# The projection's last tile in matmuls of 512 and 8 columns

**Trace summary.** How to read it: one execution, slowest core, us unless ns; L and a number is a source line. 1 busy time by engine, 2 the same in 40 slices (tenths; PEclk the granted TensorE clock), 3 DMA queues, 4 the chain that set the end, 5 groups by cost and what they waited for, 6 DMA issues and landing times. The chain is left out here.

```text
span 3182.3 us, 56354 instructions
## 1 busy us (share of the span) xinstructions
PE 2915.3 (92%) x22142; PEld 2598.7 (82%) x22142; DVE 1364.8 (43%) x2212; ACT 716.9 (23%) x1082; POOL 131.8 (4%) x150
## 2 busy tenths in 40 slices
PE   7699999999995879998988886996999999999897
PEld 4499999999994459997544565996999999999897
DVE  1422242212242537777661567435433433443434
ACT  2211222111220212221000455223222222221222
POOL 0000031000041000000000000000000000000000
PEclk8799999999997999998996898998999999999898
DMA  9766666776655653333889535431333333333421
GB/s 334 232 189 196 191 212 213 217 221 200 207 173 151 173 163 106 106 108 100 276 260 348 163 120 178 134 90 46 100 104 93 97 95 99 99 92 106 120 81 54
DMA packets 594874, 496.87 MB, mean 156 GB/s; under 512 B 37148, under 2 KB 515885, under 8 KB 593885
## 3 DMA queue, kind: packets, MB, share of 16 engines
q1 hardware_dynamic: 527912, 408.44, 43.6%
q10 hardware_dynamic: 58992, 60.59, 5.8%
q0 software_dynamic: 7840, 26.10, 2.1%
HBM read 460.02 MB, written 48.70 MB: 160 GB/s over the span
## 5 line engine op out<-in xcount | busy, mean ns | idle before, releaser
L146 PE MATMUL psum<-h_high,w_high 128*128 128x260 f32 x4992 | 1009.2, 283 | 21.6 <-DVE w_low L133 21.6
L146 PE MATMUL psum<-h_high,w_low 128*128 128x260 f32 x4992 | 1006.9, 283 | 0.0
L146 PE MATMUL psum<-h_low,w_high 128*128 128x260 f32 x4992 | 1005.2, 283 | 0.0
L146 PEld LDWEIGHTS psum<-h_high,w_high 128*128 128x128 f32 x4992 | 770.4, 189 | 35.9 <-issue 30.1
L146 PEld LDWEIGHTS psum<-h_high,w_low 128*128 128x128 f32 x4992 | 770.7, 189 | 0.0
L146 PEld LDWEIGHTS psum<-h_low,w_high 128*128 128x128 f32 x4992 | 768.9, 189 | 0.0
L133 DVE TENSOR_TENSOR w_low<-w,w_high 128x2048 fp32r<-128x2048 f32 x162 | 371.5, 2294 | 552.3 <-ACT w_high L128 552.3
L128 ACT ACTIVATE w_high<-w 128x2048 fp32r<-128x2048 f32 x162 | 309.1, 1909 | 465.5 <-PE psum L146 361.1
L628 DVE COPY pj_out<-psum 128x260 f32<-128x260 f32 x66 | 28.3, 429 | 382.7 <-PE psum L146 382.7
L576 ACT ACTIVATE pj_out<-psum 128x260 f32<-128x260 f32 x66 | 25.6, 388 | 585.4 <-PE psum L146 585.4
L1047 PE MATMUL psum<-w,cz_xt 128*128 128x256 f32 x512 | 134.5, 404 | 0.0
(11 more groups left out here) (333 smaller groups left out, 2678.2 us busy)
## 6 DMA issues: line engine op xcount, KB each, us to landing
w<-in_w_ada SPq DMA_DIRECT2D x96, 1024.0 KB, 7.8
w<-in_w_in_att SPq DMA_DIRECT2D x65, 1024.0 KB, 11.6
w<-in_w_in_conv SPq DMA_DIRECT2D x64, 1024.0 KB, 6.3
proj<-pj_out POOLq DMA_DIRECT2D x66, 260.0 KB, 4.7
cz_pg<-in_cache_nsa_cmp_k SPq DMA_DIRECT2D x128, 128.0 KB, 2.1
cz_pg<-in_cache_nsa_cmp_v SPq DMA_DIRECT2D x128, 128.0 KB, 2.2
w<-in_w_out_att SPq DMA_DIRECT2D x16, 1024.0 KB, 6.8
w<-in_w_out_conv SPq DMA_DIRECT2D x16, 1024.0 KB, 6.0
```

Of the source, the lines that this page charges most:

```text
L146: mm = pe.matmul(k.psum[:, banks + hf, 0:HC], w[:, kt, :], x[:, kt, hf * HC:(hf + 1) * HC], start=(kt == 0 and m == 0), stop=(kt == KT - 1 ...
```

**Timings so far.**

- time, median of 3 runs: 3191.79 us (3190.94 to 3193.51)
- time of the profiled execution: 3183.96 us
- its span: 3182.3 us
- mean granted clock of TensorE: 0.949
- TensorE matmul busy: 2915.3 us (92%)
- VectorE busy: 1364.8 us (43%)
- ScalarE busy: 716.9 us (23%)
- projection, first to last of its PSUM copies: 144.7 to 975 us

**Computes.**

```python
def att_project(h, w_in):
    b, t, _ = h.shape
    proj = h @ w_in
    parts = []
    start = 0
    for size in ATT_SPLIT:
        parts.append(proj[..., start:start + size])
        start += size
    ...
```

**Modification.** Tiles 0 to 64 are as before. For tile 65, a new function `matmuls_wide` takes the 520 columns as 512 (the prompt) and 8 (the samples): first all 48 matmuls of 512 columns into the first bank, then all 48 of 8 columns into the second. Each matmul still loads its own weights. The semaphore that tells the copies that the tile is finished is still raised by the last matmul. ScalarE now copies 512 columns of this tile, and VectorE the other 8. (In the copies of both engines, `last` is set for tile 65 alone.)

```diff
--- before.py
+++ after.py
@@ -146,6 +146,17 @@
                     mm = pe.matmul(k.psum[:, banks + hf, 0:HC], w[:, kt, :], x[:, kt, hf * HC:(hf + 1) * HC], start=(kt == 0 and m == 0), stop=(kt == KT - 1 and m == 2))
         mm.then_inc(self.used, 1)
 
+    def matmuls_wide(self, pe, s, banks):
+
+        k, n = self.k, self.entry(s)
+        pe.wait_ge(k.w_free[n % 4], n // 4 + 1)
+        wh, wl = (t[:, s % 2, :].rearrange("p (a n) -> p a n", n=P) for t in (k.wh, k.wl))
+        for bank, cols in ((banks, slice(0, T)), (banks + 1, slice(T, TC))):
+            for kt in range(KT):
+                for m, (w, x) in enumerate(((wh, k.hh), (wh, k.hl), (wl, k.hh))):
+                    mm = pe.matmul(k.psum[:, bank, 0:cols.stop - cols.start], w[:, kt, :], x[:, kt, cols], start=(kt == 0 and m == 0), stop=(kt == KT - 1 and m == 2))
+        mm.then_inc(self.used, 1)
+
 
     def pair(self, pe, s, banks, ready):
 
@@ -538,10 +549,13 @@
                 pe.sem_inc(kept_v, 2)
                 pe.sem_inc(sp_.used, 2)
 
-                def tile(t, j):
+                def tile(t, j, wide=False):
                     pe.wait_ge(kept_a, j * 4 + (t + 1))
                     pe.wait_ge(kept_v, j * 4 + (t + 1))
-                    sp_.matmuls(pe, t, j, t % 2 * 2)
+                    if wide:
+                        sp_.matmuls_wide(pe, t, t % 2 * 2)
+                    else:
+                        sp_.matmuls(pe, t, j, t % 2 * 2)
 
                 def body(j, seg):
                     first = seg[0]
@@ -562,7 +576,7 @@
                 rounds(pe, body, (1, bias))
                 ada.turn(pe, 15)
                 tile(64, 0)
-                tile(65, 0)
+                tile(65, 0, wide=True)
 
             @block.scalar
             def _(act):
@@ -573,7 +587,8 @@
                     act.wait_ge(sp_.used, j * 4 + (t + 3))
                     if not first:
                         act.wait_ge(stored[t % 4], j * 16 + 16 * (t // 4))
-                    nc.scalar.activation(out[:, t % 4, 0:HC], ps[:, t % 2 * 2, 0:HC], ACT.Copy).then_inc(kept_a, 1)
+                    n = T if last else HC
+                    nc.scalar.activation(out[:, t % 4, 0:n], ps[:, t % 2 * 2, 0:n], ACT.Copy).then_inc(kept_a, 1)
 
                 def exp_gate(t, j):
                     n = gate(t // 4, t % 4)
@@ -625,7 +640,8 @@
                     dve.wait_ge(sp_.used, j * 4 + (t + 3))
                     if not first:
                         dve.wait_ge(stored[t % 4], j * 16 + 16 * (t // 4))
-                    dve.tensor_copy(out[:, t % 4, HC:TC], ps[:, t % 2 * 2 + 1, 0:HC]).then_inc(kept_v, 1)
+                    n = T if last else HC
+                    dve.tensor_copy(out[:, t % 4, n:TC], ps[:, t % 2 * 2 + 1, 0:TC - n]).then_inc(kept_v, 1)
                     n = gate(t // 4, t % 4)
                     if n is not None:
                         dve.wait_ge(zone, j * 4 + (n + 1))
```

**Outcome.** New time over old: 1.002, so close to no change.

| | before | after |
|---|---|---|
| median | 3191.02 us (20 executions) | 3198.84 us (20 executions) |
| ratio, 95% interval | | 1.002 (1.0014 to 1.0027) |
| profiled execution | 3183.96 us | 3202.44 us |
| tile 65, from tile 64's copies to its own | 11.5 us | 17.7 us |
| its matmuls, start to start | 96 of 260 columns, 0.12 us | 48 of 512 columns, 0.232 us; 48 of 8 columns, 0.111 us and later 0.213 us |

The kernel is slower by 6.4 us by the ratio (3191 x 0.002; the interval is 4.5 to 8.6 us); the medians lie 7.8 us apart. Executions of one kernel lie up to 13 us apart (before: 3186.36 to 3199.12).

The account below looks back on a forecast made before the run. TensorE alone was taken to bound the end of the projection stage. The tile at 16.3 us against 11.5 (+4.8 us) and the copies' 0.17 us sum to +5.0 us, or 3196.8 us, range 3193.7 to 3199.6.

Parts of the forecast that it names:

- the 512-column matmuls: Tile 65's first pass: 213 + 12 = 225 ns each, 10.8 us for 48.
- the 8-column ones: Tile 65's second pass: too few columns to cover the next weight load; 115 ns each, 5.5 us for 48.
- the copies: Behind tile 65: ScalarE's grows from 0.39 us to about 597 ns, VectorE's 0.43 us shrinks; the longer gains 0.17 us.
- The whole tile is on the path: End of the projection stage, bounded by TensorE alone: whatever the tile gains or loses, the kernel's end moves by the same.
- The step that was missed: the clock: End of the projection: TensorE busy without a gap at granted clock 1.00 (2.4 GHz); no fall was priced.

**Why the prediction was right.**

**Outcome.** The forecast was 3196.8 us in a range of 3193.7 to 3199.6, 5.0 us slower; measured were 3198.84 us and 6.4 us by the ratio (4.5 to 8.6). It held, 0.8 us inside the upper end of the range. It was low by 1.2 us in the tile (6.2 us measured, from 11.5 to 17.7 us): the clock added 1.2 us that no term named, the 512-column matmuls 0.4 us more than their term, and the 8-column ones and the copies 0.2 us less each.

**The main cause, shown.** The last tile's second pass of 48 matmuls of 8 columns costs 6.5 us, where the columns it takes off the first pass give back 0.3 us. Each of these matmuls has a load of 128x128 weights before it that its columns don't cover, and starts 0.111 us after the one before. With 47 of the 48 left out, the tile fell from 17.7 to 11.1 us (11.5 before the change) and the kernel to 1.0003 of the time before (0.9993 to 1.0012). With 128 columns in each in place of 8, they still started 0.11 us apart. Where the weights have 32 columns in place of 128, matmuls of one moving column start 0.03 us apart (a later stage of the kernel before, clock 1.00), so it is the load that is paid. With each 8 set behind the 512 of the same weights, a couple took 0.34 us, 0.232 + 0.111. The Trainium skill (TensorE: Matmul & The Clock Gate, section LDWEIGHTS) gives the columns of the weights over 1.2 as a load's nanoseconds, 107 ns for 128; the 111 ns here agree, at full clock, and the 0.03 us at 32 columns agree with its 27 ns.

**The whole tile is on the path.** The prediction said that nothing else acts at the end of the stage, so the tile's loss goes to the end unchanged. The stretch from the copies to the next stage's first load was 9.7 us before and 9.6 us after, and a tile longer by 6.2 us made a kernel slower by 6.4 us (4.5 to 8.6). What the stages behind may add is told under Open.

**The 512-column matmuls.** Forecast 225 ns each by adding the 12 ns of overhead that a 260-column one has over its columns; they took 232 ns. What a matmul takes over its columns was not the same for both widths: 19 ns here, so 11.2 us for 48 of them in place of 10.8. Why it is more at 512 columns no run shows.

**The 8-column matmuls at full clock.** Forecast 115 ns each, between 107 and 127 ns read off fp32 matmuls of one and nine columns; they took 111 ns. Rows of another type priced these well; the loads there had the same 128x128 shape. 48 of them are 5.3 us against 5.5.

**The step that was missed: the clock.** The prediction priced every matmul of the tile at a clock of 1.00, without saying that it could fall. It fell to half 3.8 us into the second pass, with the engine busy all the time, and the last dozen matmuls started 0.213 us apart in place of 0.111. That is 1.2 us, about the difference between this tile's 17.7 us and the 16.5 us of the same tile with 128 columns in the second pass, where the clock held. That the narrow matmuls brought the fall was shown by moving them: with the narrow pass first the clock fell 9 us earlier, in the middle of the tile, and the tile took 19.7 us; with narrow and wide alternating it stayed at 1.00 to the end. The Trainium skill (TensorE: Matmul & The Clock Gate, Part 1) says that the clock is set by how busy TensorE has been of late; the traces show that the profile's busy share gives no warning of it: it stood at 100% before the fall.

**The copies.** ScalarE's copy grew from 0.39 to 0.60 us as forecast, and 0.17 us were put down for it. Nothing came of it: GpSimd issued the store 0.90 us after the copies' start, and 1.00 us where both copies have 260 columns. The longer copy ended later (0.60 against VectorE's 0.43 us), but the issue followed its end by 0.30 us, and where VectorE's copy ended last it followed by 0.57 us.

**The order of the work.** Taking the tile in two passes costs nothing by itself: with halves of 260 in two passes the tile took 11.5 us and the kernel 1.0005 of the time before (0.9995 to 1.0014).

**The sum.** 11.5 - 0.3 (first pass 11.2) + 5.3 (bare loads) + 1.2 (half clock) = 17.7 us. With all 66 tiles in this form the projection lost 531 us over 65 tiles, of which, by estimate, the mean clock of 0.84 accounts for at most 218 us and the loads for about 4.8 us a tile.

**Open.** From its first load to its first matmuls on `zeros`, the following stage took 98.3 us in the profile after and 94.2 before. With a short last tile the others show 94.6 and 94.6, with a long one 97.5, 97.0, 95.7 and, all tiles wide, 95.8. So in each of the five profiles with a long tile this stage is longer too, by 1 to 4 us. Its mean granted clock from 40 to 60 us behind that load is 0.88 in the three short ones and 0.77 to 0.84 in the five long ones, and its first matmuls on `ip_k` come at 40.1 to 40.5 us against 40.7 to 42.7. Whether the clock or the DMA is the cause, and what of it reaches the kernel's end, no run shows. The upper end of the ratio leaves 2.4 us for it (8.6 - 6.2). The prediction's step that the kernel's end moves by exactly what the tile loses is therefore shown only to within some 2 us.

**What to carry to other kernels.**

Where every matmul loads 128x128 weights of its own, none costs less than its load, here 0.111 us: 8 columns cost as much as 128, and 260 only 0.009 us more. So a split should keep each part wide enough to cover a load: 260 + 260 hides both loads (0.240 us), 512 + 8 hides one and pays the other bare (0.343 us). If a narrow remainder can't be avoided, set its matmuls between wide ones. That doesn't hide their loads (the tile was still 4.8 us longer), but the clock held, whereas a stretch of narrow matmuls brought TensorE to half its clock while the profile called it busy, and wide work behind that stretch paid for it. A large change in one of 66 tiles is read from the distance between two copies in the trace; the groups of the page and a single execution's time don't show it.

**What was not expected of the hardware.**

- The granted clock fell with TensorE 100% busy in the profile: 3.8 us after the first 8-column matmul in the change, and about 4.7 us after it where the narrow pass went first. There it came back after 13 wide matmuls (5.7 us). With 128 columns a matmul at the same spacing of 0.11 us it did not fall in the 5.5 us of the pass.
- The distance of load-bound matmuls follows the clock: 0.111 us at the full level and 0.213 us at the half.
- What a matmul took over its columns at 2.4 GHz was 12 ns at 260 columns and 19 ns at 512. At the half level the 512s started 0.427 us apart, which is 512 columns at 1.2 GHz with nothing over.
- The store's issue followed the end of VectorE's copy by 0.57 us, and that of ScalarE's by 0.30 us.
